# Second-gate tiles before the one-hot counts, broadcasts two units ahead, and the first gate summed inside the second projection

### What does this kernel compute?

```python
mod = (silu(c) @ w_ada + b_ada).reshape(B, 6, 1, 2048)          # w_ada: 2048 x 12288
shift1, scale1, gate1, shift2, scale2, gate2 = mod[:, 0], ..., mod[:, 5]
h = rmsnorm(x, g_pre_mix) * (1.0 + scale1) + shift1
q_lat, kv_lat, k_rope, mq, mk, mv = split(h @ w_in)             # 768, 512, 64, 3 x 1024
o = concat([rmsnorm(latent_attention(q_lat, kv_lat, k_rope)), rmsnorm(block_attention(mq, mk, mv))])
x = x + gate1 * rmsnorm(o @ w_out, g_post_mix)
h2 = rmsnorm(x, g_pre_ffn) * (1.0 + scale2) + shift2
# PEER: per token and head the top 16 of 128*128 experts by product keys, 8 heads
ids, g = top16(h2 @ w_peer_q, sub_keys_1, sub_keys_2)
y2 = sum_k gelu(h2 . u_experts[ids_k]) * g_k * v_experts[ids_k]
x = x + gate2 * rmsnorm(y2, g_post_ffn)
```

### What does the change do?

The product that sums the first gate moves into the p2 loop, after its row block 10; ScalarE copies it to `gg2`, and later TensorE adds the bias row and that copy (through the identity) in bank 0. `ADA_AT` moves from (26, 28, 29, 31) to (28, 30, 32, 34). The `gate2` tiles are taken 4, 1, 2, 1 and not 3, 1, 2, 2 around the routing work. In the loop over the units, TensorE does the broadcast (or the shared dots) of unit n + 2, and not n + 1, ahead of the v product of unit n.

```diff
--- before.py
+++ after.py
@@ -50,12 +50,13 @@
 WT = KD // 2
 G_GATE1, G_SHIFT2, G_SCALE2 = QUARTERS, QUARTERS + 1, QUARTERS + 2
 ADA_TILES = QUARTERS * QT + 3 * WT
-ADA_AT = (26, 28, 29, 31)
+ADA_AT = (28, 30, 32, 34)
 OUT_AFTER = {4: 33, 5: 35, 6: 36, 7: 37}
 G2_RING = 1
 MULTI = 5
 MULTI_AT = (0, 1, 8, 15, 22)
 OUTSIDE = float(2 ** 20)
+AHEAD = 2
 
 F32 = mybir.dt.float32
 BF16 = mybir.dt.bfloat16
@@ -290,7 +291,7 @@
         v_full = [sem(f"v_full{q}") for q in range(ROWS)]
         w_used, ada_used, ones_ok, c_exp, c_ok = map(sem, ("w_used", "ada_used", "ones_ok", "c_exp", "c_ok"))
         x_sq, x_mm, x_aff, x_root, xr_ok, h_ok = map(sem, ("x_sq", "x_mm", "x_aff", "x_root", "xr_ok", "h_ok"))
-        mod_mm, mod_ok = sem("mod_mm"), sem("mod_ok")
+        mod_mm, mod_ok, gate1_ev, gate1_mm = map(sem, ("mod_mm", "mod_ok", "gate1_ev", "gate1_mm"))
         p1_ev, kv_sq, kv_mm, kv_aff, kv_root, kv_ok = map(sem, ("p1_ev", "kv_sq", "kv_mm", "kv_aff", "kv_root", "kv_ok"))
         q_sq, q_ev, q_mm, q_aff, q_root, q_ok, mv_ev = map(sem, ("q_sq", "q_ev", "q_mm", "q_aff", "q_root", "q_ok", "mv_ev"))
         mq_mm, mq_ev, ql_mm, ql_ev = map(sem, ("mq_mm", "mq_ev", "ql_mm", "ql_ev"))
@@ -477,6 +478,14 @@
                     for b in range(KKV):
                         last = mm(ps[:, 7, T:2 * T], ones[:, :], kvsq[:, b, :], start=b == 0, stop=b == KKV - 1)
                     last.then_inc(kv_mm, 1)
+                if k == KD // 2 + 2:
+
+                    pe.wait_ge(p1_ev, 7)
+                    pe.wait_ge(ada_used, KD * (G_GATE1 + 1))
+                    for j in range(HS):
+                        last = mm(ps[block_rows(j), 6, :], ones[:, 0:OWN], acc[:, G_GATE1 % 2, j * CB:(j + 1) * CB],
+                                  start=True, stop=True)
+                    last.then_inc(mod_mm, 1)
 
             def token_sum(col, n, parts, ready, done):
 
@@ -505,6 +514,7 @@
             last.then_inc(kt_mm, 1)
 
             pe.wait_ge(mq_ev, 1)
+            pe.wait_ge(gate1_ev, 1)
             for g in range(2):
                 for j in range(HS):
                     last = mm(ps[block_rows(j), 6, g * T:(g + 1) * T], qT[:, g, j, :], mkT[:, g * HS + j, :],
@@ -634,7 +644,11 @@
                 repeated(bank, r, start=False).then_inc(mod_mm, 1)
 
             pe.wait_ge(ld_wide, 16)
-            mod_wide(G_GATE1, 0, R_GATE1)
+            repeated(0, R_GATE1, stop=False)
+            pe.wait_ge(gate1_ev, 1)
+            for j in range(HS):
+                last = mm(ps[block_rows(j), 0, :], ident[:, j * OWN:(j + 1) * OWN], gg2[:, :], start=False, stop=True)
+            last.then_inc(gate1_mm, 1)
             pe.wait_ge(o_ok, 1)
             own_product("out", 4, lambda k: oT[:, k, :])
             for bank, r in ((5, R_OM), (6, R_PF), (3, R_OF)):
@@ -680,7 +694,7 @@
 
             pe.wait_ge(csb_ok, 1)
             repeated(7, R_GATE2, stop=False)
-            gate2(0, 3)
+            gate2(0, 4)
 
 
             pe.wait_ge(tabs_ok, 1)
@@ -694,7 +708,7 @@
                 if t % 4 == 3:
                     last.then_inc(oht_mm, 1)
             both.then_inc(cnt_mm, 1)
-            gate2(3, 4)
+            gate2(4, 5)
 
             pe.wait_ge(slots_ok, 1)
             for g in range(OWN // 4):
@@ -704,14 +718,14 @@
                 for t in range(4 * g, 4 * g + 4):
                     last = mm(ps[:, 4 + g % 3, (t % 4) * NK:(t % 4 + 1) * NK], oh1T[:, t, :], slots[:, :], start=True, stop=True)
                 last.then_inc(look_mm, 1)
-            gate2(4, 6)
+            gate2(5, 7)
 
             pe.wait_ge(gw_ok, 1)
             for t in range(OWN):
                 c0 = (t % 16) * 3 * MULTI
                 last = mm(ps[:, 2 + t // 16, c0:c0 + 3 * MULTI], oh1[:, t, :], gw[:, t, :], start=True, stop=True)
             last.then_inc(gam_mm, 1)
-            gate2(6, KD // 2)
+            gate2(7, KD // 2)
 
             def broadcast(t):
 
@@ -749,13 +763,21 @@
             pe.wait_ge(idx_ok, 1)
             pe.wait_ge(gam_ok, 1)
             pe.wait_ge(g2_ok, 1)
+
+            def first_half(n):
+
+                kind, i = UNITS[n]
+                if kind == "own":
+                    broadcast(i)
+                else:
+                    shared_dots(n, i)
+                    shared_sum(i)
+
+            for n in range(AHEAD):
+                first_half(n)
             for n, (kind, i) in enumerate(UNITS):
-                if kind == "multi":
-                    shared_dots(n, i)
-                if n + 1 < len(UNITS) and UNITS[n + 1][0] == "own":
-                    broadcast(UNITS[n + 1][1])
-                if kind == "multi":
-                    shared_sum(i)
+                if n + AHEAD < len(UNITS):
+                    first_half(n + AHEAD)
                 pe.wait_ge(v_full[n % ROWS], 16 * (n // ROWS + 1))
                 if kind == "own":
                     pe.wait_ge(mix_ok, i + 1)
@@ -808,6 +830,8 @@
                 fn(flat(mkT[:, 2 * b:2 * b + 2, :]), ps[:, 3 + b, :], ACT.Copy).then_inc(p1_ev, 1)
             act.wait_ge(p1_ev, 2)
             fn(flat(kvsq[:, :, :]), flat(kvT[:, :, :]), ACT.Square).then_inc(kv_sq, 1)
+            act.wait_ge(mod_mm, G_GATE1 + 1)
+            fn(gg2[:, :], ps[:, 6, :], ACT.Copy).then_inc(gate1_ev, 1)
             act.wait_ge(kv_aff, 1)
             fn(rkv, rkv, ACT.Sqrt).then_inc(kv_root, 1)
 
@@ -1067,7 +1091,7 @@
             ada(ADA_AT[3], ADA_TILES)
 
 
-            dve.wait_ge(mod_mm, 1 + G_GATE1)
+            dve.wait_ge(gate1_mm, 1)
             dve.wait_ge(wide_ev, 1)
             link(tt(om[:, :], ps[:, 0, :], om[:, :], ALU.mult))
             tt(t1[:, :], ps[:, 4, :], om[:, :], ALU.mult)
```

### Where does the old version spend its time?

How to read it: one execution, slowest core, us unless ns; L and a number is a source line. 1 busy time by engine, 2 the same in 40 slices (tenths; PEclk the granted TensorE clock), 3 DMA queues, 4 the chain that set the end, 5 groups by cost and what they waited for, 6 DMA issues and landing times.

```text
span 745.4 us, 5928 instructions; the slowest of 8 cores (737.7 to 745.4 us)
## 1 busy us (share of the span) xinstructions
PE 496.6 (67%) x2342; PEld 218.6 (29%) x2342; DVE 344.5 (46%) x560; ACT 96.5 (13%) x227; POOL 95.8 (13%) x119
## 2 busy tenths in 40 slices
PE   0429369969987676787762136847473769868676
PEld 0327247757522222232510001101121413213111
DVE  0855557455544333004677353202990164474544
ACT  2100010100200000023110001101110322322112
POOL 1000000000000000000000000000016253554500
PEclk9859859998876686778866555567566676777655
DMA  8999999999999999987999999999989999999993
GB/s 275 338 345 335 346 340 333 345 339 345 344 341 345 339 335 340 337 288 233 324 339 341 343 348 346 313 344 341 349 300 306 342 343 331 325 346 339 322 339 120
DMA packets 25673, 243.10 MB, mean 326 GB/s; under 512 B 5373, under 2 KB 6141, under 8 KB 6269
## 3 DMA queue, kind: packets, MB, share of 16 engines
q0 software_dynamic: 16560, 145.06, 57.0%
q1 hardware_dynamic: 8496, 97.22, 38.7%
q10 hardware_dynamic: 590, 0.45, 0.2%
HBM read 260.59 MB, written 0.26 MB: 350 GB/s over the span
## 4 chain that ended last, share of the span: by engine, by line
DMA 49%; PE 22%; DVE 18%; issue 4%; ACT 4%; another core or an unknown queue 3%; DVEq 0%; ACTq 0%; POOL 0%; POOLq 0%; SPq 0%
DMA ring<-w_ada 23%; DMA wring<-w_p 12%; DMA wring<-w_pq 7%; DVE u_rows L1215 6%; PE ps L465 5%; DVE acc L954 4%; DMA v_rows<-v_experts,idx_v 4%; DMA wring<-w_out 3%; PE ps L452 2%; PE ps L766 2%; PE ps L734 2%; PE ps L447 1%; PE ps L617 1%; PE ps L723 1%
## 5 line engine op out<-in xcount | busy, mean ns | idle before, releaser
L954 DVE SCALAR_TENSOR_TENSOR acc<-ring,small,acc 128x1024 f32<-128x1024 f32 (+1 forms) x105 | 182.7, 1740 | 106.0 <-DMA ring<-w_ada 103.0
L465 PE MATMUL ps<-wring,hT 128*128 128x512 f32 x128 | 81.2, 793 | 30.2 <-DMA wring<-w_p 29.4
L1215 DVE SCALAR_TENSOR_TENSOR u_rows<-u_rows,ps 128x1024 f32<-128x1024 f32 x64 | 75.5, 1218 | 36.0 <-PE ps L723 24.2
L367 POOL DMA_DIRECT2D ring<-w_ada x40 | 21.8, 547 | 390.3 <-DVE acc L954 389.5
L766 PE MATMUL ps<-v_rows,mixw 128*32 128x512 f32 x256 | 48.9, 846 | 25.3 <-ACT mixw L908 12.6
L452 PE MATMUL ps<-hT,wring 128*128 128x256 f32 x256 | 62.3, 399 | 0.0
L617 PE MATMUL ps<-wring,oT 128*32 128x512 f32 x128 | 25.7, 960 | 46.2 <-DMA wring<-w_out 46.2
L465 PEld LDWEIGHTS ps<-wring,hT 128*128 128x128 f32 x128 | 30.3, 249 | 80.4 <-issue 40.8
L452 PEld LDWEIGHTS ps<-hT,wring 128*128 128x128 f32 x256 | 49.2, 197 | 13.4 <-issue 7.0
L723 PE MATMUL ps<-hbw,sel 96*128 96x512 bf16 x128 | 47.7, 496 | 2.6 <-DVE u_rows L1215 2.1
L447 PE MATMUL ps<-hT,wring 128*128 128x256 f32 x128 | 38.3, 453 | 15.6 <-ACT hT L800 15.6
(11 more groups left out here) (253 smaller groups left out, 459.6 us busy)
## 6 DMA issues: line engine op xcount, KB each, us to landing
ring<-w_ada POOLq DMA_DIRECT2D x40, 2048.0 KB, 29.9
wring<-w_p SPq DMA_DIRECT2D x16, 1408.0 KB, 27.4
wring<-w_out SPq DMA_DIRECT2D x8, 2048.0 KB, 21.5
wring<-w_pq SPq DMA_DIRECT2D x8, 2048.0 KB, 25.0
wring<-w_gate SPq DMA_DIRECT2D x7, 2048.0 KB, 19.0
wring<-w_p SPq DMA_DIRECT2D x8, 1600.0 KB, 26.7
wring<-w_uq SPq DMA_DIRECT2D x3, 1536.0 KB, 9.8
hT<-x_all SPq DMA_DIRECT2D x1, 2048.0 KB, 13.5
```

The lines of the kernel that those rows point to most:

```text
L367: pool.dma_start(ring[:, n % RING, :], src).then_inc(ada_full[n % RING], 16)
L465: mm(ps[:, n, :], hT[:, k, t * P:(t + 1) * P], w_tile(m)[:, c * 512:(c + 1) * 512], start=k == 0, stop=k == KD - 1)
L954: ins = stt(a, src, cs[:, k:k + 1], a, ALU.mult, ALU.add)
L1215: stt(half, half, 1.0, flat(ps[:, 1 + 2 * hf:3 + 2 * hf, :]), ALU.mult, ALU.mult, accum_out=dots[:, i, hf:hf + 1]).then_inc(u_dot, 1)
```

### How fast was the old version?

| what | value |
|---|---|
| median of 3 runs | 747.09 us |
| profiled execution, its own time | 747.23 us |
| its span on core 2, the slowest | 745.4 us |
| spans of the 8 cores | 737.7 to 745.4 us |
| PE, DVE, ACT, POOL busy | 67%, 46%, 13%, 13% |
| chain that ended last | DMA 49%, PE 22%, DVE 18% |
| moved by DMA | 243.10 MB, mean 326 GB/s |

### Did it help?

Run time stayed within half a per cent, down by 0.42%.

The change brings 743.48 us as a median of 20 runs (740.85 to 750.41), beside 747.13 us of the kernel before in 20 runs (742.32 to 749.56): ratio 0.9958, 95% interval 0.9938 to 0.9978, that is 3.1 us less. The forecast was 736 us with a range of 731 to 743, so the direction held and the size did not. The profiled execution of the kernel after took 744.26 us.

The account below looks back on a forecast made before the run. The prediction took the kernel as bound by its weight traffic, most slices near 345 GB/s. It summed 747.1 - 7.5 (attention) - 3 (gate2 tiles) - 0.5 (broadcasts) = 736 us, with 8 chances in 10 for 731 to 743.

Parts of the forecast that it names:

- the 7.5 us forecast for it: Attention, 320 to 360 us: two w_ada tiles more in flight and first gate summed in p2 take 7.5 us off.
- I count 7 to 8 of the 9.8 us: Attention, 320 to 360 us: 3.4 MB short of 345 GB/s is 9.8 us; two more w_ada tiles win 7 to 8.
- some microseconds: End of p2: TensorE leaves it some microseconds later, as the extra w_ada tiles share DMA engines with the last p2 tiles.
- counter-case: p2 into attention: extra tiles only slow p2, attention starts 12 us later, gap reopens, about 750 us; slower at all: 0.06.
- The gap: Attention, 320 to 360 us: DMA at 285, 209, 286 GB/s because GpSimd issued no w_ada for 57 us; 9.8 us short.
- the moved product and its copy off the path: First gate's product, moved into p2, and its copy: claimed off the path, with no term in the sum.
- 3 us, or 4, from the gate2 tiles: 540 to 550 us: fourth gate2 tile taken ahead of the counts frees its slot 13 us earlier; 3 us, or 4.
- 0 to 1 us forecast: Loop over the units: broadcasts two ahead release shared u rows earlier, but 8 units are buffered; 0 to 1 us.

Follow-up runs that it names:

- the old first part: Kernel before with only the gate2 tiles taken 4, 1, 2, 1 (ratio 0.9951), or only broadcasts two units ahead (0.9981); first gate and ADA_AT unchanged.

### Why was the prediction right in direction and wrong in size?

**Main cause.** The change gained 3.1 us (747.13 to 743.48 us, ratio 0.9958) where 11 us were forecast, because its largest part, the two w_ada tiles more in flight and the first gate summed in p2, does not shorten the path. With that part alone, on another and slower chip, a kernel took 758.82 us where the kernel before took 760.11 us (ratio 0.9981, 0.9948 to 1.0015), and the mean of the 8 spans, which scatters less than the slowest core, was 751.8 us beside 751.9 us (uncertainty of a difference, here and below, two standard errors: 1.0 us), so nothing was left of the 7.5 us forecast for it. The part whose gain is clear of noise is the order of the gate2 tiles: alone 756.88 us beside 760.11 us (0.9951, 0.9922 to 0.9980).

**The step that failed: "I count 7 to 8 of the 9.8 us".** The prediction took the DMA rate of 285, 209 and 286 GB/s between 320 and 360 us as time that two more tiles would win back, and saw that they "share the DMA engines with the last p2 tiles", but put the delay down as "some microseconds", for which 9.8 less 7 to 8 leaves some 2 us. The price was the whole gain. Over the 8 cores p2 ended 10.3 us later, and the attention took 1.9 us more; the out stage, with fewer w_ada tiles left, took 8.4 us less and the pq stage 1.4 us less. So the credit of the two stages came, 9.8 us in all; the debit of 12.2 us on the same path was not in the sum, and at the end of the out product the kernel after was 3.8 us behind, at the end of pq 2.4 us. The prediction did name this debit, but only in its counter-case, at 12 us and with no credit against it, which gave 750 us.

Before the change TensorE on core 2 had the last four p2 tiles in hand and went from 304.93 us on without waiting; after it, it waited for the last of them until 332.48 us. Over the cores the 13th of the 16 products of p2 was done at 310.6 us before and 311.2 us after, and the next three at 316.9, 321.9 and 326.7 us before, at 320.0, 331.8 and 337.0 us after: the delay begins behind the two tiles of w_ada, which went out at 304 and 309 us. On the slower chips the 13th product was done at 315 to 318 us in every kernel, and the 16th at 332 us with the old first part and at 344 us with the new one.

The Trainium skill, DMA: Bandwidth & Descriptors, section "Issuing engines are not separate DMA queues", says that transfers started by ScalarE, SyncE or GpSimd run on the same 16 DMA engines and interleave. The traces agree: with more w_ada tiles from GpSimd in flight, SyncE's w_uq tiles landed in 18.6 us instead of 9.8 us and its w_out tiles in 32.5 us instead of 21.5 us. TensorE never waited for w_uq in either kernel; it waited for the p2 and the w_out tiles.

**The gap was not a hole in the work, it was the two rings being full.** Filled at one place, it came back at the next one where nothing could be issued. The rate over 310 to 484 us, mean over the cores, was 329 GB/s before and 324 GB/s after; within it, 310 to 345 us rose from 288 to 341, 345 to 380 us fell from 326 to 286, and 457 to 484 us fell from 345 to 303. There w_ada has run out, and the four slots of the other ring hold pq tiles that TensorE may not touch before h2 is there. With tiles 32 and 33 held back until the 13th p2 tile was used, the window 310 to 380 us had 328 GB/s over the cores (on its own chip 306 and 311 in two kernels with the old first part, 310 with the new one), but 457 to 484 us only 298. That kernel took 753.03 us in 6 executions, ratio 0.9897 (0.9857 to 0.9938): the timing of the two tiles seems worth 0.6% against the whole change, yet with tiles 30 and 31 held too it was 0.9929 (0.9903 to 0.9955) beside 0.9956 (0.9927 to 0.9985). The mean of the 8 spans puts the second at 1.5 us (uncertainty 1.0) under the whole change beside it, so how much a better placement brings is not settled. One reason why it is not more shows in the traces: with either hold the 14th and 15th products of p2 are nearly on time again (within 2 us), but the 16th is still 6 to 7 us late, and on 3 or 4 of the 8 cores TensorE then waits for w_uq or w_uk, up to 5.7 us. A hold until the last p2 tile has landed was not tried.

**A late root was not it.** The prediction had the moved product and its copy off the path. The change puts ScalarE's copy of the gate ahead of the root of the kv norm, and VectorE stood 22 us for that root. With the copy behind the root the two tiles went out at 290 and 300 us and not at 304 and 309, and the time did not move: 755.49 us, with 755.74 us for the whole change beside it. So the copy does hold VectorE up, but it costs no time that can be seen.

**The step that held: 3 us, or 4, from the gate2 tiles.** The prediction said that the fourth tile, taken ahead of the counts, frees its slot 13 us earlier. The tile had landed, TensorE took it only behind the counts, and SyncE waited 20 us for the slot. Taken earlier, the wait is 7.1 us, and 540 to 550 us goes from 244 to 339 GB/s. Alone this gave 3.7 us (0.49% of 760 us), between 1.5 and 5.9; the mean of the 8 spans gives 3.0 us (uncertainty 1.0).

**Broadcasts two units ahead: 0 to 1 us forecast.** Alone 758.72 us, ratio 0.9981 (0.9943 to 1.0020); the mean of the 8 spans is 1.6 us less, with an uncertainty of 1.4. GpSimd's wait for the shared u rows fell from 28.0 to 17.1 us in the whole change, with new waits of 16.7 us for v rows beside it; the rate of 580 to 700 us did not change (337 and 335 before, 336 and 336 after). On the slowest core it is not shown to be worth anything alone.

**What stays open.** The ratios of the three parts multiply to 0.991, and the whole change has 0.996. Each interval is some 0.3% wide to either side, so this may be chance or may be that the parts spoil each other; no run here tells. In the profiled executions the mean span fell by 3.0 us, while the units behind the second gate alone took 4.1 us less (175.2 to 171.1 us). The traces of the single parts hint at where that comes from: on their chip the units took 178.2 us with neither the new gate2 order nor the broadcasts two ahead, 177.4 us with either of them alone, and 174.4 us in a kernel that has both. So the two together seem to bring what neither brings alone. These are single executions, and no kernel with just these two parts was run.

### What carries over to other kernels?

A stretch where the DMA engines idle is only won if what fills it would otherwise have been waited for, and if it can be issued in that stretch and not ahead of it. When several rings keep the engines full, an earlier issue on one is a later landing on the other: look up which ring TensorE waits for just before the gap, and charge the extra bytes to it at full price (4.2 MB at 345 GB/s are 12.2 us as an estimate; p2 came 10.3 us late, and 11.5 us with that part alone). Then look for the next place where all slots are full; if the stage that frees them has not moved, the gap will be there.

A finished tile that sits in a ring slot because the engine's program has another block first is cheap to find (one long wait of the issuing engine for one line), and taking it earlier was the one part whose gain alone was clear of noise.

### What was not expected of the hardware?

Tiles of one size landed in very different times, by what else was in flight: w_uq tiles of 1.5 MB took 9.8 us before, 18.6 us after, and 25.3 us (on another chip) with w_ada tiles 30 to 33 held back towards the end of p2; w_out tiles of 2 MB took 21.5, 32.5 and 40.8 us in the same three kernels.

The granted TensorE clock of the attention fell, and not on all cores alike. On core 2 the stretch 345 to 360 us had 1.00, the level of 2.4 GHz, before and 0.64, a mix of the two levels, after; TensorE had been busy 9.34 of the 12 us from 320 us on before, and 6.16 of them after, waiting for the p2 tile. Over the whole attention cores 2 and 3 were granted 0.64 and 0.68 after (0.81 and 0.79 before), and their attention, from the end of p2 to the uv product, took 51.8 and 49.8 us (45.5 and 45.8 before). The other six cores were granted 0.82 to 0.85 after (0.85 before) and took 0 to 1.8 us more. So most of the 1.9 us by which the mean attention grew lies on the two cores whose clock fell; no core of either kernel waited for w_uq or w_uk there. Why the clock fell on these two and not on the others, which had waited for the same tile, the traces do not tell: core 1 had been busy 6.24 of the 12 us and kept 0.89.
